# First block's weights and own rows in four common tiles, and the second gate's weights split ahead of evacuations that wait for norms

**Profile.** One profiled execution on the slowest core, in us unless ns is written; L12 is line 12 of the kernel. 1 busy time (PEld: TensorE's weight loads), 2 busy tenths in 40 slices (PEclk: granted clock), 3 DMA queues, 4 the chain that ended last, 5 costly groups with the idle time before them and its releaser, 6 DMA issues.

```text
span 292.5 us, 4822 instructions; the slowest of 8 cores (291.4 to 292.5 us)
## 1 busy us (share of the span) xinstructions
PE 281.2 (96%) x1411; PEld 235.9 (81%) x1411; DVE 196.3 (67%) x393; ACT 142.8 (49%) x291; POOL 13.3 (5%) x25
## 2 busy tenths in 40 slices
PE   6899998999999999999999999999999999999992
PEld 6798766888888888887888888888888898789881
DVE  2677559788988778768378368547746944728553
ACT  4667499978455445535356057136415524333030
POOL 0000100000000100001001001000100000001100
PEclk9999999999999999999999999999999999999998
DMA  5999983973995643343223323211204004534303
GB/s 140 322 324 334 342 279 106 295 255 118 277 315 187 149 135 111 92 112 126 75 65 110 109 72 110 108 37 39 71 1 146 0 9 195 167 136 154 63 14 129
DMA packets 15256, 42.62 MB, mean 146 GB/s; under 512 B 1920, under 2 KB 2048, under 8 KB 15232
## 3 DMA queue, kind: packets, MB, share of 16 engines
q1 hardware_dynamic: 15088, 42.32, 45.6%
q10 hardware_dynamic: 144, 0.00, 0.0%
HBM read 41.27 MB, written 1.05 MB: 145 GB/s over the span
## 4 chain that ended last, share of the span: by engine, by line
PE 82%; DMA 5%; DVE 3%; ACT 3%; issue 3%; SPq 2%; POOL 1%; DVEq 0%; POOLq 0%; ACTq 0%
PE proj L808 40%; PE proj L683 22%; PE proj L911 7%; DMA kv_sb<-w_blocks 5%; PE ps_state L747 4%; PE proj L854 3%; DVE w_sb L1296 2%; SPq L527 2%; ACT w_sb L1027 1%; PE ps_pair L824 1%; PE ps_pair L828 1%; PE ps_pair L891 1%; PE ps_pair L888 1%; PE ps_turn L731 1%; PE ps_turn L841 1%
## 5 line engine op out<-in xcount | busy, mean ns | idle before, releaser
L808 PE MATMUL proj<-w_sb,x_sb 128*128 128x512 f32 x504 | 120.0, 394 | 0.3 <-ACT tok L1125 0.3
L808 PEld LDWEIGHTS proj<-w_sb,x_sb 128*128 128x128 f32 x504 | 93.1, 188 | 19.5 <-issue 0.5
L683 PE MATMUL proj<-w_sb,x_sb 128*128 128x512 f32 x336 | 79.4, 393 | 1.5 <-DVE w_sb L1296 1.3
L683 PEld LDWEIGHTS proj<-w_sb,x_sb 128*128 128x128 f32 x336 | 62.2, 188 | 15.5 <-issue 2.9
L1101 ACT CAST x_sb<-stage 128x512 fp32r<-128x512 f32 x30 | 18.1, 623 | 39.3 <-DVE stage L1403 37.3
L1432 DVE TENSOR_TENSOR x_sb<-stage,x_sb 128x512 fp32r<-128x512 f32 x30 | 20.2, 686 | 17.9 <-ACT x_sb L1101 17.8
L662 POOL TENSOR_TENSOR rs<-zs,minus_half 128x1 f32<-128x1 f32 x16 | 9.9, 626 | 194.6 <-DVE zs L1367 194.6
L1018 ACT ACTIVATE stage<-stage 128x1024 f32<-128x1024 f32 x14 | 14.9, 1066 | 2.7 <-DMA stage<-x_rows 2.7
L1403 DVE TENSOR_TENSOR stage<-stage,proj 128x512 f32<-128x512 f32 x12 | 8.2, 683 | 11.2 <-PE proj L772 11.2
L1432 DVE TENSOR_TENSOR x_sb<-s_sb,x_sb 128x512 fp32r<-128x512 f32 x12 | 8.3, 692 | 9.0 <-ACT x_sb L1101 8.4
L747 PEld LDWEIGHTS ps_state<-kv_sb 128*128 128x128 f32 x112 | 13.7, 191 | 0.6
(11 more groups left out here) (181 smaller groups left out, 360.5 us busy)
## 6 DMA issues: line engine op xcount, KB each, us to landing
stage<-x_rows SPq DMA_DIRECT2D x17, 512.0 KB, 4.4
stage<-x_turned SPq DMA_DIRECT2D x24, 256.0 KB, 2.8
stage<-w_blocks SPq DMA_DIRECT2D x8, 512.0 KB, 6.3
kv_sb<-w_blocks SPq DMA_DIRECT2D x7, 512.0 KB, 8.5
stage<-w_out_att SPq DMA_DIRECT2D x4, 512.0 KB, 4.5
stage<-w_out_ret SPq DMA_DIRECT2D x4, 512.0 KB, 3.7
biased<-w_pairs SPq DMA_DIRECT2D x3, 512.0 KB, 6.6
stage<-x_turned SPq DMA_DIRECT2D x2, 512.0 KB, 7.2
```

What stands on the lines that cost most here:

```text
L683: mm = nc.tensor.matmul(bank[:, 0:width], rows(xp, k), w_part(b, wp, k), start=(first and k == ks[0] and xp + wp == 0), stop=(last and k = ...
L808: mm = nc.tensor.matmul(bank[:, :], left(g, xp)[:, k, :], w_sb[:, RIGHT_SLOT[p], wp, k, :], start=(p in ("P1", "P5", "P2") and k == 0 and ...
```

**Timings so far.**

- time, median of 3 runs: 295.31 us (294.49 to 334.47)
- profiled execution, its own time: 294.28 us
- its span, slowest core: 292.5 us
- TensorE matmul busy: 281.2 us (96%)
- TensorE weight load busy: 235.9 us (81%)
- VectorE busy: 196.3 us (67%)
- ScalarE busy: 142.8 us (49%)
- GpSimd busy: 13.3 us (5%)
- granted TensorE clock, mean of each core: 0.988 to 0.999
- moved by DMA on this core: 42.62 MB, mean 146 GB/s

**Computes.**

```python
h = rms_norm(x, g_pre)
proj = jnp.einsum('bsd,dc->bsc', h, w_in)
rq, rk, rv, rg, aq, ak, av, ag = jnp.split(proj, bounds, axis=-1)
ret = retention(rq, rk, rv) * jax.nn.silu(rg)
att = swa_sink_attention(aq, ak, av, sinks) * jax.nn.silu(ag)
out = jnp.einsum('bsc,cd->bsd', jnp.concatenate([ret, att], axis=-1), w_out)
x = x + rms_norm(out, g_post)
```

**Change tried.** The tiles of akav's weights and of the core's own turned rows, which came in six loads (four of 256 KB, two of 512 KB), now come in four loads of 512 KB: tile `("f", i)` holds the weights of k = 2i and 2i+1 in its first half and the rows of both own chunks for the same two k in its second half. The turned rows of the chunk before, `("x", 2)`, come third of five. From each f tile three steps are split: the weights of one k, those of the other, then the rows. akav's third chunk is multiplied in three turns instead of one. All blocks now have four pieces of two k. On ScalarE `w_high(3, 0)` and `w_high(3, 1)` (the first half of rg's weights) move ahead of the evacuation of aq's second chunk and of `att_high(0)`, and `x_square(2)` and akav's evacuations 1 and 2 move behind `w_high(3, 3)`; VectorE's order follows. On the host the arrays `x_own`, `x_own_late`, `w_akav` and `w_akav_late` become one array `first`.

```diff
 
 COL = {"rq": 0, "rk": 512, "rv": 1024, "rg": 1536, "aq": 2048, "ak": 2560, "av": 2688, "ag": 2816}
 BLOCKS = ["aq", "akav", "ag", "rg", "rq", "rv", "rk"]
-W_PIECES = [2 if b == "akav" else 4 for b in BLOCKS]
+W_PIECES = 4
 
 W_HOME = [(0, 1), (2,), (3, 4), (0, 1), (3, 4), (0, 1), (3, 4)]
 RV, RK = BLOCKS.index("rv"), BLOCKS.index("rk")
 
 
 AKAV = BLOCKS.index("akav")
-UNITS = [(AKAV, OWN), (AKAV, 0), (AKAV, 1)]
+UNITS = [(AKAV, t) for t in range(OWN + 1)]
 UNITS += [(b, t) for b in range(len(BLOCKS)) if b != AKAV for t in range(OWN)]
 OWN_UNITS = len(UNITS)
 BANKED = [u for u in UNITS if u[0] != AKAV]
...
 
 FIRST_STEPS = []
 EARLY_LOADS = []
-for _piece, _ks, _per in ((("w", 1, 0), (0, 1), 1), (("o",), (0, 1), 2), (("w", 1, 0), (2, 3), 1), (("o",), (2, 3), 2),
-                          (("x", 2), (0, 1, 2, 3, 4, 5, 6, 7), 4), (("w", 1, 1), (4, 5, 6, 7), 1),
-                          (("o",), (4, 5, 6, 7), 2), (("w", 0, 0), (0, 1), 1), (("w", 0, 1), (2, 3), 1),
-                          (("w", 0, 2), (4, 5), 1), (("w", 0, 3), (6, 7), 1)):
-    FIRST_STEPS += [(_piece, _ks[_i:_i + _per]) for _i in range(0, len(_ks), _per)]
-    EARLY_LOADS.append((_piece, _ks))
-EARLY_LOADS += [("ident", None), (("w", 2, 0), None), (("w", 2, 1), None)]
-
-
-AKAV_TURNS = [(0, (0, 1)), (1, (0, 1)), (0, (2, 3)), (1, (2, 3)), (2, range(KT)), (0, (4, 5)), (1, (4, 5)),
-              (0, (6, 7)), (1, (6, 7))]
+
+
+def first_steps(piece, *steps):
+    EARLY_LOADS.append(piece)
+    FIRST_STEPS.extend((piece, ks) for ks in steps)
+
+
+def first_tile_steps(i):
+    return (2 * i,), (2 * i + 1,), (2 * i, 2 * i + 1)
+
+
+first_steps(("f", 0), *first_tile_steps(0))
+first_steps(("f", 1), *first_tile_steps(1))
+first_steps(("x", 2), (0, 1, 2, 3))
+first_steps(("f", 2), *first_tile_steps(2))
+FIRST_STEPS.append((("x", 2), (4, 5, 6, 7)))
+first_steps(("f", 3), *first_tile_steps(3))
+for _p in range(4):
+    first_steps(("w", 0, _p), (2 * _p,), (2 * _p + 1,))
+EARLY_LOADS += ["ident", ("w", 2, 0), ("w", 2, 1)]
+
+
+AKAV_TURNS = [(0, (0, 1)), (1, (0, 1)), (0, (2, 3)), (1, (2, 3)), (2, (0, 1, 2, 3)), (0, (4, 5)), (1, (4, 5)),
+              (2, (4, 5)), (0, (6, 7)), (1, (6, 7)), (2, (6, 7))]
 
 WARM_UPS = 10
 
 
 PIECES = [("n", 0), ("w", 2, 2), ("w", 2, 3), ("n", 1), ("n", 2)]
-PIECES += [("w", b, p) for b in range(3, len(BLOCKS)) for p in range(W_PIECES[b])]
+PIECES += [("w", b, p) for b in range(3, len(BLOCKS)) for p in range(W_PIECES)]
 PIECES += [("x", 3), ("n", 3), ("h", 2), ("n", 4), ("n", 5)]
 
 
...
         def by_head(ap):
             return ap.rearrange("p (h n) -> p h n", n=P)
 
-        early_home = {("o",): flat(stage[:, 0:2, :]), ("x", 2): stage[:, 2, :],
+        early_home = {("f", 0): flat(v_own[:, :, :]), ("f", 1): stage[:, 0, :], ("f", 2): flat(biased[:, :, :]),
+                      ("f", 3): stage[:, 1, :], ("x", 2): stage[:, 2, :],
                       ("w", 0, 0): flat(tok[:, :, :]), ("w", 0, 1): flat(q_t[:, :, :]),
-                      ("w", 0, 2): flat(k_t[:, :, :]), ("w", 0, 3): flat(kv_sb[:, 0, :, :]), ("w", 1, 0): flat(v_own[:, :, :]),
-                      ("w", 1, 1): flat(biased[:, :, :]),
-                      ("w", 2, 0): flat(gates[:, 0, :, :]),
-                      ("w", 2, 1): flat(gates[:, 1, :, :])}
+                      ("w", 0, 2): flat(k_t[:, :, :]), ("w", 0, 3): flat(kv_sb[:, 0, :, :]),
+                      ("w", 2, 0): flat(gates[:, 0, :, :]), ("w", 2, 1): flat(gates[:, 1, :, :])}
 
         k_sb, v_sb = kv_sb[:, 0, :, :], kv_sb[:, 1, :, :]
         ak_f, av = akav[:, 0, :, :], akav[:, 1, :, :]
...
                 return x_turned[ROW_ORDER[chunk], :, :, :].rearrange("h p c -> p h c")
 
             def load_early(i):
-                piece, part = EARLY_LOADS[i]
+                piece = EARLY_LOADS[i]
                 if piece == "ident":
                     sp.dma_start(ident, consts[:, C_IDENT:C_IDENT + P]).then_inc(ident_in, 16)
-                    return
-                if piece[0] == "x":
+                elif piece[0] == "x":
                     sp.dma_start(early_home[piece].rearrange("p (h c) -> p h c", h=2),
                                  turned_rows(piece[1])).then_inc(early_in[i], 16)
-                    return
-                if piece[0] == "o":
-                    raw = x_own[part[0] // 2, :, :] if part[0] < HALF_KT else x_own_late
-                elif piece[1] == AKAV:
-                    raw = w_akav[part[0] // 2, :, :] if part[0] < HALF_KT else w_akav_late
-                else:
-                    raw = source(piece)
-                cols = slice(0, DM) if part is None else tile_cols(piece, part)
-                sp.dma_start(early_home[piece][:, cols], raw).then_inc(early_in[i], 16)
+                else:
+                    raw = first[piece[1], :, :] if piece[0] == "f" else source(piece)
+                    sp.dma_start(early_home[piece], raw).then_inc(early_in[i], 16)
 
             def load(n):
                 before = [m for m in range(n) if HOME[m] == HOME[n]]
...
                 elif HOME[n] == 3:
                     sp.wait_ge(warmed, 1)
                 else:
-                    kept = {0: (("o",), (2, 3)), 1: (("o",), (6, 7)), 2: (("x", 2), (4, 5, 6, 7)),
+                    kept = {0: (("f", 1), (2, 3)), 1: (("f", 3), (6, 7)), 2: (("x", 2), (4, 5, 6, 7)),
                             4: (("w", 0, 3), (7,)), 5: (("w", 0, 1), (3,)), 6: (("w", 0, 2), (5,)),
-                            7: (("w", 1, 0), (3,)), 8: (("w", 1, 1), (7,))}[HOME[n]]
+                            7: (("f", 0), (0, 1)), 8: (("f", 2), (4, 5))}[HOME[n]]
                     sp.wait_ge(first_lo, FIRST_STEPS.index(kept) + 1)
                 home = piece_home(n)
                 if PIECES[n][0] == "x":
...
             evacuate(0, 0)
             w_high(2, 3)
             evacuate(AKAV, 0)
-            evacuate(AKAV, 1)
+            w_high(3, 0)
             evacuate(0, 1)
-            x_square(2)
+            w_high(3, 1)
             att_high(0)
-            w_high(3, 0)
             evacuate(2, 0)
-            w_high(3, 1)
-            evacuate(AKAV, 2)
             w_high(3, 2)
             w_high(3, 3)
+            x_square(2)
+            evacuate(AKAV, 1)
+            evacuate(AKAV, 2)
             evacuate(2, 1)
             att_high(1)
             for b in range(3, len(BLOCKS)):
...
             own_square(1)
             row_var(1)
             gate_scales(1)
+            w_low(3, 0)
+            w_low(3, 1)
+            keep_turned(0)
+            make_gate("ag", 0)
+            w_low(3, 2)
+            w_low(3, 3)
             row_var(2)
-            keep_turned(0)
-            w_low(3, 0)
-            make_gate("ag", 0)
-            for p in range(1, 4):
-                w_low(3, p)
             make_gate("ag", 1)
             keep_turned(1)
             for b in range(3, len(BLOCKS)):
...
         have = OWN * (core + 1)
         rows[SLOTS - have:] = x[:have]
         turned = rows.reshape(SLOTS, P, 2, HALF_KT, P).transpose(0, 2, 4, 3, 1)
-        first = turned[EARLY:, 0].reshape(OWN, P, 2, 2, P).transpose(2, 1, 0, 3, 4)
-        late = turned[EARLY:, 1].transpose(1, 0, 2, 3)
-        in_maps.append({"x_own": np.ascontiguousarray(first).reshape(2, P, SEC),
-                        "x_own_late": np.ascontiguousarray(late).reshape(P, DM), "x_rows": rows,
+        own = turned[EARLY:].reshape(OWN, 2, P, 2, 2, P).transpose(1, 3, 2, 0, 4, 5).reshape(4, P, SEC)
+        in_maps.append({"first": np.concatenate([w_akav, own], axis=2), "x_rows": rows,
                         "x_turned": np.ascontiguousarray(turned).reshape(SLOTS, 2, P, SEC),
                         "consts": shape_constants(core), **shared})
 
```

More of the change, by code:

```diff
@@ L154, with layer @@
 OUT_AFTER = {("att", 0): "P1", ("att", 1): "P5", ("ret", 0): "P6", ("ret", 1): "P2"}
-def layer(nc, x_own, x_own_late, x_turned, x_rows, w_blocks, w_akav, w_akav_late, w_pairs, w_late, w_k_late, w_out_att,
-          w_out_ret, g_pre, sinks, g_post, consts, out):
+def layer(nc, first, x_turned, x_rows, w_blocks, w_pairs, w_late, w_k_late, w_out_att, w_out_ret, g_pre, sinks, g_post,
+          consts, out):
     ctx = ExitStack()
@@ L368, in staged @@
             if piece in early_home:
-                return early_home[piece], (early_in[EARLY_LOADS.index((piece, None))], 16)
+                return early_home[piece], (early_in[EARLY_LOADS.index(piece)], 16)
             if piece in PIECES:
@@ L373, in staged @@
             return stage[:, N_STAGE, :], (n_in, 16 * (piece[1] - 5))
-        def tile_cols(piece, ks):
-            if piece[0] == "o":
-                width, k0 = 2 * P, ks[0]
-            elif piece[0] == "x":
-                width, k0 = P, ks[0]
-            elif piece[1] == AKAV:
-                width, k0 = 2 * P, ks[0] % HALF_KT
-            else:
[L383 to L387, removed]
         def prev_late(part):
@@ L406, in w_part, with w_tiles, w_raw @@
```

(64 more changed lines are left out.)

4 lines of the change are left out of this document (removed).

**Predicted.** TensorE was taken to bound the kernel over the whole span, so its idle places count. From 295.3 us, 1.3 us at rg and 0.5 us at the start were taken off: 293.5 us, range 291.8 to 295.4 us.

**Outcome.** New time over old: 0.9961, so close to no change.

The changed kernel takes 293.89 us (median of 8 runs, 293.44 to 294.38), the kernel before in the same comparison 295.12 us. The ratio is 0.9961 with a 95% interval of 0.9950 to 0.9972, so by the ratio the change saves 1.15 us (0.8 to 1.5 us). Single runs of 334 to 336 us, which the kernel before and others showed, are left out of all ratios.

What follows compares the result with a forecast made beforehand.

Steps and rivals of the forecast that it cites:

- The step on rg: Start of rg: with two weight pieces split ahead, TensorE's waits of 0.49 and 0.83 us should go, saving 1.3 us.
- The step on the start: Load stream at the start: same bytes in fewer, longer transfers win back half of a 1.1 us hole, 0.5 us.
- the price that the prediction did name: At the start: a tile's two weight splits (0.91 us) no longer run while its rows are still on their way.
- The rival: First matmul 0.9 us later; rg's first piece not landed, evacuations held, rg's wait stays: 296.2 us; no chance of its own.
- The bound that the forecast put on an earlier start of the first block: At ag: its last low weights, written at 33.6 us just when TensorE came, allow no more gain from that alone.

**Why the prediction was right in direction and range, and what was wrong in its two steps.**

**The outcome and its main cause.** Forecast were 293.5 us, 1.8 us less than before: 1.3 us from rg and 0.5 us from the start. The change saves 1.15 us (ratio 0.9961) because the new order on ScalarE and VectorE removes TensorE's waits ahead of rg. With that order alone the kernel took 292.60 us against 294.51 us, ratio 0.9945, 1.6 us less. The common tiles take part of this back: alone they made 295.94 us, ratio 1.0043, 1.3 us more. The two ratios multiply to 0.9988, and 0.9961 was measured; the intervals of the parts (0.9928 to 0.9963 and 1.0028 to 1.0058) leave room for that only just (0.9956 to 1.0021 for the product of their ends). What the tiles cost beside the new order is 0.5 us by the two ratios (0.9961 against 0.9945), with intervals that allow nothing as well as 1.3 us. That the forecast came within 0.65 us of the measured saving is in part luck: one step was too small and the other had the wrong sign, and the two errors offset each other.

**The step on rg** said that TensorE's two idle times, 0.49 and 0.83 us, go: 1.3 us. The mechanism was right and the size was too small. In the kernel before the time from the transposes behind ag to those behind rg was 13.58 us on core 0, in the changed kernel 11.37 us: 2.2 us, and 1.79 us on the mean core. Most of the missing part was in the same rows, and the rest in a third gap further on. A group of 6 matmuls cut off by a wait was shown as busy for 1.62 us, but inside an unbroken block 6 matmuls take 6/48 of 11.02 us (the changed kernel's block of rg, from 43.02 to 54.04 us), 1.38 us. The other 0.24 us is what the row gives the last matmul beyond its share of a block, and it belongs to the loss as well. Measured from start to start, the three gaps cost 0.74, 1.07 and 0.35 us. This is the chain of the kernel before around the third (start us, length us, what):

```profile
44.65 1.60 PE proj L683 x6
46.26 0.13 issue
46.38 8.47 PE proj L683 x36
```

Here the view shows a gap of 0.13 us, but from 44.65 to 46.38 us there are 1.73 us for work of 1.38 us, so 0.35 us were lost.

**The step on the start** said that the same bytes in fewer, longer transfers win back half of a hole in the load stream, 0.5 us. It had the wrong sign. First, the stream moved little more, and what it moved more didn't bring the fourth 512 KB earlier. By 12.5 us the mean core had moved 2.72 MB before and 2.73 MB after: the hole was filled (231 GB/s from 5 to 7.5 us in place of 172, mean of the cores), but 244 in place of 267 GB/s ahead of it and 293 in place of 324 behind it balanced that. In the other five kernels with common tiles it was 2.78 to 2.88 MB, and with the order alone 2.74 MB, so the forecast had some ground. But ScalarE began to split the fourth 512 KB at 11.8 to 12.3 us on the mean core of all six kernels with common tiles, and at 11.9 and 11.6 us in the two without. The Trainium skill, "DMA: Bandwidth & Descriptors", section "Bandwidth", advises batching transfers to 1 MiB and more. For the step from 256 to 512 KB at the head of a stream of queued transfers the traces show at most 6% more bytes by 12.5 us (2.88 against 2.72 MB), and no earlier landing.

Second, the price that the prediction did name, weights and rows split one after the other, was left out of the sum, and it counts in the late tiles. "The fourth load" is in what follows the fourth 512 KB of the stream. Before, it was the weights of k = 4 to 7, and TensorE worked on the third chunk's 12 late matmuls while the own rows were on their way. With common tiles the fourth load brings weights and rows of k = 4 and 5. TensorE had done more ahead of it, and then stood still. Core 1 of the changed kernel, timeline of TensorE and of the split it waits for:

```profile
11.17 1.73 PE L700 MATMUL ps_state<-w_sb,x_sb 128*128 128x256 f32 x12
14.14 0.48 PE L700 MATMUL ps_pair<-w_sb,x_sb 128*128 128x256 f32 x2 [1.24 <-ACT x_sb L1161]
14.94 1.52 PE L700 MATMUL ps_pair<-w_sb,x_sb 128*128 128x256 f32 x10 [0.31 <-DVE x_sb L1596]
16.29 1.09 PE L700 MATMUL ps_state<-w_sb 128*128 128x256 f32 x6
17.22 1.74 PE L700 MATMUL ps_pair<-w_sb,x_sb 128*128 128x256 f32 x12
18.80 0.98 PE L700 MATMUL ps_state<-w_sb 128*128 128x256 f32 x6
19.61 11.07 PE L700 MATMUL proj<-w_sb,x_sb 128*128 128x512 f32 x48
```

```profile
12.58 0.91 ACT L1159 ACTIVATE w_sb<-biased,gain 128x256 fp32r<-128x256 f32 x2 [2.78 <-DMA biased<-first]
13.39 0.60 ACT L1161 CAST x_sb<-biased 128x512 fp32r<-128x512 f32 x1
```

The first matmul on the tile comes 1.56 us behind the first split, and the 36 matmuls that are then left take 5.47 us (14.14 to 19.61) with a wait for the rows' low part and in four small turns. From the fourth load to aq that is 7.03 us. The same core before, beginning at the same point of the work:

```profile
11.93 1.71 ACT L1166 ACTIVATE w_sb<-biased,gain 128x256 fp32r<-128x256 f32 x4 [0.18 <-DMA biased<-w_akav_late]
...
13.56 1.70 PE L707 MATMUL ps_state<-w_sb 128*128 128x256 f32 x12
15.10 3.49 PE L707 MATMUL ps_pair<-w_sb,x_sb 128*128 128x256 f32 x24
18.43 11.06 PE L707 MATMUL proj<-w_sb,x_sb 128*128 128x512 f32 x48
```

There the 36 matmuls took 4.87 us (13.56 to 18.43), and 6.50 us had gone since the split of the fourth load at 11.93 us. With the late tiles put back to weights first and rows after, and the early tiles kept, it took 6.30 to 6.53 us on the four cores at the full clock, against 7.03 or 7.04 us in the changed kernel. Averaged over all executions, each against the kernel before in the same comparison, the mean core of that kernel was 1.7 us faster than before, against 1.2 us with the late tiles kept and the early ones fetched in four transfers, and 1.8 us with the new order alone. So the late tiles delay the mean core by 0.5 to 0.6 us: this part is shown.

Third, the time is that of the latest core, and the early tiles spread the cores. In the profiled executions without common tiles the latest core began to split its fourth load at 12.4 us and reached aq at 19.0 to 19.2 us. In those of all six kernels that were run with common tiles, early, late or both, it was 13.0 to 13.6 us and 20.1 to 20.6 us. Over all executions, the slowest core's span lay 0.6 us above the mean core's before and with the order alone, 1.14 us with the whole change, and 1.57 us with the early tiles kept and the late ones put back. With the late tiles kept and the early ones fetched in four transfers of 256 KB it was 0.77 us. So each half costs the kernel something, in a way of its own: the late tiles delay all cores, the early ones spread them. With the late tiles put back the mean core gained and the slowest did not (293.63 us, ratio 0.9976); with the early ones in four transfers the cores came together again but stayed late (293.47 us, ratio 0.9968). The slowest core was 0.7 and 1.0 us faster than before in these two, and 1.8 us with no common tile. That neither beat the whole change (0.9961) would mean that the two costs don't add up, but intervals of some 0.35 us to either side are too wide to say so.

With both early tiles fetched whole, the later core of a pair is the one that got less of the first stretch of the stream: in four kernels, so in 16 pairs of neighbouring cores, the core with the lower GB/s from 2.5 to 5 us split its fourth load later in every one, by 0.2 to 2.5 us. Why a pair shares unevenly is open. All kernels with common tiles, with late ones alone too, read from the one array `first`; a kernel with the old transfers read from the new array was not tried.

**The rival** in the prediction gave 296.2 us: first matmul 0.9 us later, and rg's first piece not landed when ScalarE reaches it. Both premises came true (1.38 us later on core 0, and a wait of 1.42 us for the piece), but the second did no harm, since the evacuation that it held was waiting for its norm for another 0.44 us. Nor did the first: with the first tile fetched in two transfers the first matmul came 1.1 us earlier on the mean core, and the time stayed that of the change (293.60 us, ratio 0.9967). The bound that the forecast put on an earlier start of the first block, the last low part of ag's weights at 33.6 us, never came into play, as the first block got later.

**TensorE's clock** was not what set the time. The changed kernel lets TensorE idle for 2.26 us ahead of akav on core 0 and the granted clock then reads 0.50 from 10 to 12.5 us, 1.2 GHz. Sixteen warm-up matmuls in place of ten kept it up (22 matmuls in 3.04 us, where 24 had taken 5.83 us on core 6) and brought the stretch from the fourth load to aq to 7.03 to 7.06 us on all eight cores, from up to 7.80 us. The kernel took 293.83 us, ratio 0.9977, since the latest core waits for its load at any clock. The clock column alone doesn't tell the whole of it: on core 4 of the changed kernel 24 matmuls took 5.83 us too, at a granted clock that reads 1.00 from 7.5 to 12.5 us, so the length of the matmuls has to be looked at as well. The Trainium skill, "TensorE: Matmul & The Clock Gate", section "Part 1: The HAM clock gate", has the same two levels, half rate when the engine has been idle and full rate when it has been busy. The trace agrees: 0.50 behind the idle time, 1.00, that is 2.4 GHz, from 7.5 to 15 us with sixteen warm-ups.

**What to carry to other kernels.**

Price a wait of a pipelined engine from the start of the group ahead of it to the start of the next, less what that group takes inside an unbroken block, and not by the idle time in the row: here 2.2 us stood behind 1.3 us on core 0. When operands that are used together are put in one transfer, ask what the engine has to do until the whole transfer is split: weights ahead of rows gave it 12 matmuls, the common tile none. Where the slowest of eight cores is the time, look at the spread of a landing time over the cores, not at its mean or at one core, and take it from many executions: the spans of the cores showed what one profile of each kernel left open.

**What the runs showed of the hardware that was not expected.**

**Two cores share the start of the stream unevenly.** GB/s from 2.5 to 5 us by core, one profiled execution each:

| kernel | 0, 1 | 2, 3 | 4, 5 | 6, 7 |
|---|---|---|---|---|
| before (first transfers 256 KB) | 253, 254 | 311, 265 | 255, 270 | 288, 243 |
| new order alone (256 KB) | 237, 248 | 243, 252 | 257, 288 | 252, 300 |
| first tile in two (256 KB) | 221, 294 | 275, 248 | 234, 266 | 242, 273 |
| early tiles in four (256 KB) | 246, 231 | 226, 210 | 243, 231 | 225, 229 |
| whole change (512 KB) | 191, 305 | 173, 305 | 173, 306 | 186, 310 |
| tiles alone (512 KB) | 198, 323 | 203, 323 | 320, 208 | 288, 191 |
| 16 warm-ups (512 KB) | 162, 303 | 315, 209 | 318, 198 | 300, 188 |
| late tiles undone (512 KB) | 311, 190 | 208, 318 | 334, 183 | 178, 341 |

```profile
core 2: us, PE busy (x) PEld busy (x) DVE busy (x) ACT busy (x) POOL busy (x), PEclk, DMA share, GB/s
2.50:5.00 2.50, 2.50 (x13) 2.50 (x13) 0.00 (x0) 0.53 (x2) 0.00 (x0) 1.00 0.64 173
...
core 3: us, PE busy (x) PEld busy (x) DVE busy (x) ACT busy (x) POOL busy (x), PEclk, DMA share, GB/s
2.50:5.00 2.50, 2.50 (x13) 2.50 (x13) 0.00 (x0) 0.53 (x2) 0.00 (x0) 1.00 0.89 305
```

The fence is from the windows of the changed kernel. With a first transfer of 512 KB one core of each neighbouring pair gets 162 to 209 GB/s and the other 288 to 341, and which of the two it is differs between these executions. In the changed kernel the core that gets less begins to split 1.1 to 1.8 us later. With 256 KB the two of a pair differ by 73 GB/s at most, and in all other pairs by less than 50. What they share there is not shown.

**A transfer of 4 KB landed late beside long ones.** `gain`, 4 KB on ScalarE's own queue, is issued at 1.05 us (1.06 us before). DMA issues up to 24 us (out<-in, queue, count, KB, median us to landing), core 0, before and then after:

```profile
gain<-g_pre ACTq DMA_DIRECT2D x1, 4.0 KB, 3.4
```

```profile
v_own<-first SPq DMA_DIRECT2D x1, 512.0 KB, 5.2
...
gain<-g_pre ACTq DMA_DIRECT2D x1, 4.0 KB, 5.5
```

It landed 3.4 us after its issue before and 5.5 us after it now, behind the first tile (5.2 us); over the eight cores it was 2.8 to 3.7 us before and is 4.1 to 5.9 us now. The timeline names it as the last thing that ScalarE's first split, at 6.68 us, waited for. The Trainium skill, "DMA: Bandwidth & Descriptors", section "Queues, rings and completion order", says that each DMA engine goes round-robin between the queues, a packet at a time. That fits a small load which falls behind when the packets of the other queue get longer. No run here moved this load, so the cause is argued, not shown.
